# Two fused transformer layers: the gate products on 64 rows, and four moves in loads, out-projection, turned tiles and the first sum

### Which function is being tuned?

```python
# first layer: norm of the input, projection, and the norm of the attention output
h = rms_norm(x, attn_pre_g); proj = h @ w_in                    # 1024 x 2304
y_a = rms_norm(y_a, swa_out_g)                                  # over 512 channels
mix = concat([y_a, y_b]); x = x + rms_norm(mix @ w_out, attn_post_g)
# second layer: gates of the recurrence, 16 blocks of 64 channels
xb = x.reshape(B, S, 16, 64)
r = sigmoid(einsum('bsgi,gij->bsgj', xb, w_a) + b_a)
i = sigmoid(einsum('bsgi,gij->bsgj', xb, w_x) + b_x)
a = exp(-8 * r * softplus(-lam)); b_in = sqrt(1 - a * a) * (i * x)
```

### What was edited?

Five edits. The first weight panel comes in one load, two of the input's loads change queues, the input's chunk is converted before the panel, and panel 2's rest is computed by VectorE after the sum of squares. Four of the out-projection's last tiles are worked on ahead of chunk 7. In turn_all the last token tile is turned for chunks 0 to 3 before chunk 4. The squares of the first four attention tiles are added by VectorE, and one product sums them a little later. The gate weights of r and i share one 128x128 tile per channel block: a product reads 64 rows and gives both gates of a block, one in each half of the output's partitions; ScalarE reads the halves apart, and the bias of i is swapped to match.

```diff
-LO_ON_DVE = [True] * 2 + [False] * (NPANELS - 2)
+LO_ON_DVE = [True] * 3 + [False] * (NPANELS - 3)
...
-        RGW = at("RGW", [P, 2, 8, P], 0)
+        RGW = at("RGW", [P, 8, P], 0)
...
+        FIRST_TILES = [(0, 4), (0, 5), (0, 6), (1, 4)]
...
-            for q in range(3):
-                piece = slice(512 * q, 512 * q + 512 if q < 2 else 2048)
-                sp.dma_start(RAW[:, 0, piece], panels[0][:, piece]).then_inc(raw_in[0] if q == 2 else first_in[q], 16)
-            sp.dma_start(XT[:, 4:6, :], xT_chunks(2)).then_inc(loaded_x[2], 16)
+            sp.dma_start(RAW[:, 0, :], panels[0]).then_inc(raw_in[0], 16)
+            for k in (2, 3):
+                sp.dma_start(XT[:, 2 * k:2 * k + 2, :], xT_chunks(k)).then_inc(loaded_x[k], 16)
...
-                turn_back(norm, y, 4, (0, 1, 2))
+                pe.wait_ge(once("tok_factor"), 4 * TURN[norm] + 4)
+                for c in range(4):
+                    turn_back(norm, y, c, (3,))
+                turn_back(norm, y, 4, range(NB))
                 last_out()
-                turn_back(norm, y, 5, (0, 1, 2))
-                pe.wait_ge(once("tok_factor"), 4 * TURN[norm] + 4)
-                for c in range(6):
-                    turn_back(norm, y, c, (3,))
+                turn_back(norm, y, 5, range(NB))
...
-            keep_warm(16)
+            keep_warm(18)
...
-                for c in tiles:
-                    pe.wait_ge(once("mix_sq"), c + 1)
-                    mm = pe.matmul(PX[:, 3 if k < 3 else 1, :], O512[:] if k == 0 else O128[:], MSQ[:, c, :], start=(c == tiles[0]),
-                                   stop=(c == tiles[-1]))
-                mm.then_inc(once("mix_sum"), 1)
+                pe.matmul(PX[:, 3 if k < 3 else 1, :], O128[:] if k else O512[:], MSQ[:, 3 + k if k else 0, :], start=True,
+                          stop=True).then_inc(once("mix_sum"), 1)
...
+                if w == 19:
+                    mix_sums(0)
                 att_turn(w)
...
-                if w >= 18 and w % NB == 2:
+                if w >= 22 and w % NB == 2:
                     mix_sums((w - 18) // NB)
...
-            high_chunk(7, range(4)).then_inc(panel_done, 1)
             p = FIRST["out1"][0] + 3
             pe.wait_ge(w_lo, p + 1)
+            pe.wait_ge(evac, p - 1)
+            for t, c in FIRST_TILES:
+                out_pass(PX[:, (0, 2)[t], :], p, t, c, 4)
+            high_chunk(7, range(4)).then_inc(panel_done, 1)
...
                 for m in range(2):
-                    pe.matmul(PX[:, m, :], RGW[:, 0, 2 * t + m, :], XC[:, t % 2, m, :], start=True, stop=True)
-                    mm = pe.matmul(PX[:, 2 + m, :], RGW[:, 1, 2 * t + m, :], XC[:, t % 2, m, :], start=True, stop=True)
+                    for h in range(2):
+                        rows = slice(h * HD, (h + 1) * HD)
+                        mm = pe.matmul(PX[:, 2 * m + h, :], RGW[rows, 2 * t + m, :], XC[rows, t % 2, m, :], start=True, stop=True)
...
                 for m in range(2):
-                    step_(act.activation(r_[:, m, :], PX[:, m, :], ACT.Tanh, bias=HALF_B[:, 2 * t + m:2 * t + m + 1], scale=0.5))
+                    for h in range(2):
+                        rows = slice(h * HD, (h + 1) * HD)
+                        step_(act.activation(r_[rows, m, :], PX[rows, 2 * m + h, :], ACT.Tanh,
+                                             bias=HALF_B[rows, 2 * t + m:2 * t + m + 1], scale=0.5))
...
                 for m in range(2):
-                    ins = act.activation(i_[:, m, :], PX[:, 2 + m, :], ACT.Tanh,
-                                         bias=HALF_B[:, 8 + 2 * t + m:8 + 2 * t + m + 1], scale=0.5)
+                    for h in range(2):
+                        rows, other = slice(h * HD, (h + 1) * HD), slice((1 - h) * HD, (2 - h) * HD)
+                        ins = act.activation(i_[rows, m, :], PX[other, 2 * m + h, :], ACT.Tanh,
+                                             bias=HALF_B[other, 8 + 2 * t + m:8 + 2 * t + m + 1], scale=0.5)
...
+            dve.wait_ge(loaded_c, 16)
+            split("x1_split", "x1_hi", XT, "attn_pre", tiles=(0, 1))
             for k in range(2):
                 dve.wait_ge(once("first_hi"), k + 1)
...
             add_pairs("n1", SQ1, 3)
+            lo(0, 3)
...
+                if w == 18:
+                    dve.wait_ge(once("mix_sq"), 4)
+                    link(dve.tensor_tensor(MSQ[:, 0:2, :], MSQ[:, 0:2, :], MSQ[:, 2:4, :], ALU.add))
+                    dve.tensor_tensor(MSQ[:, 0, :], MSQ[:, 0, :], MSQ[:, 1, :], ALU.add).then_inc(once("mix_acc"), 1)
```

More of the change, by code:

```diff
@@ L235, in build @@
         loaded_lam = sem("loaded_lam")
-        first_in = [sem("first_in0"), sem("first_in1")]
         loaded_c = sem("loaded_c")
@@ L607, in mix_sums @@
             def mix_sums(k):
-                tiles = range(4) if k == 0 else [3 + k]
                 if k == 0:
@@ L611, in mix_sums @@
                     pe.wait_ge(once("v_copied"), 5)
+                    pe.wait_ge(once("mix_acc"), 1)
                 else:
                     pe.wait_ge(once("mix_r"), k)
+                    pe.wait_ge(once("mix_sq"), k + 4)
                 if k == 3:
                     pe.wait_ge(once("low_out"), 6)
-                for c in tiles:
-                    pe.wait_ge(once("mix_sq"), c + 1)
-                    mm = pe.matmul(PX[:, 3 if k < 3 else 1, :], O512[:] if k == 0 else O128[:], MSQ[:, c, :], start=(c == tiles[0]),
-                                   stop=(c == tiles[-1]))
-                mm.then_inc(once("mix_sum"), 1)
+                pe.matmul(PX[:, 3 if k < 3 else 1, :], O128[:] if k else O512[:], MSQ[:, 3 + k if k else 0, :], start=True,
+                          stop=True).then_inc(once("mix_sum"), 1)
             def diff_pv(h):
@@ L667, in _ @@
             high_chunk(6, range(4))
-            high_chunk(7, range(4)).then_inc(panel_done, 1)
             p = FIRST["out1"][0] + 3
             pe.wait_ge(w_lo, p + 1)
+            pe.wait_ge(evac, p - 1)
+            for t, c in FIRST_TILES:
+                out_pass(PX[:, (0, 2)[t], :], p, t, c, 4)
+            high_chunk(7, range(4)).then_inc(panel_done, 1)
             for t in range(NB):
-                if t == 1:
-                    pe.wait_ge(evac, p - 1)
                 if t == 3:
@@ L677, in _ @@
                 for c in range(4, DC):
-                    mm = out_pass(o, p, t, c, 4)
+                    if (t, c) not in FIRST_TILES:
+                        mm = out_pass(o, p, t, c, 4)
                 mm.then_inc(once("y1_tile") if t < 3 else panel_done, 1)
@@ L985, in _ @@
             act.dma_start(COL[:], cols_in).then_inc(loaded_c, 16)
-            for k in (0, 1, 3):
+            for k in (0, 1):
                 act.dma_start(XT[:, 2 * k:2 * k + 2, :], xT_chunks(k)).then_inc(loaded_x[k], 16)
+            act.wait_ge(loaded_c, 16)
             for k in range(4):
[L989 to L997, removed]
                 act.wait_ge(loaded_x[k], 16)
@@ L1000, in _ @@
                     act.activation(XH[:, c, :], XT[:, c, :], ACT.Copy, scale=col("attn_pre", c)).then_inc(once("x1_hi"), 1)
+                if k == 0:
+                    act.wait_ge(raw_in[0], 16)
+                    for q in range(2):
+                        act.activation(WH[:, 0, 2 * q:2 * q + 2, :].rearrange("p a b -> p (a b)"),
+                                       RAW[:, 0, 512 * q:512 * q + 512], ACT.Copy).then_inc(once("first_hi"), 1)
+                if k == 1:
+                    act.activation(WH[:, 0, 4:8, :].rearrange("p a b -> p (a b)"), RAW[:, 0, 1024:2048], ACT.Copy).then_inc(w_hi, 1)
             squares("n1", SQ1, XT, (0,))
@@ L1424, in _ @@
                     .then_inc(once("first_lo"), 1)
-                if k == 0:
-                    dve.wait_ge(loaded_c, 16)
-                split("x1_split", "x1_hi", XT, "attn_pre", tiles=(2 * k, 2 * k + 1))
+            split("x1_split", "x1_hi", XT, "attn_pre", tiles=(2, 3))
             dve.wait_ge(w_hi, 1)
@@ L2144 @@
         cols(twice(a["idx_ln_gain_2"])), cols(twice(a["idx_ln_bias_2"])),
-        *[cols(a["conv_w_2"][k]) for k in range(4)], cols(a["conv_b_2"]), cols(a["b_rg_a_2"]), cols(a["b_rg_x_2"]),
+        *[cols(a["conv_w_2"][k]) for k in range(4)], cols(a["conv_b_2"]), cols(a["b_rg_a_2"]), cols(a["b_rg_x_2"].reshape(8, 2, 64)[:, ::-1].reshape(1024)),
         cols(a["lru_lambda_2"]), cols(a["final_norm_gain_2"]), sink], 1)
@@ L2148 @@
     lamv = np.broadcast_to(lamv[None], (128, 4, 64))
-    rgw = np.zeros((128, 2, 8, 128), np.float32)
+    rgw = np.zeros((128, 8, 128), np.float32)
     for k, name in enumerate(("w_rg_a_2", "w_rg_x_2")):
@@ L2152 @@
         for m in range(2):
-            rgw[64 * m:64 * m + 64, k, :, 64 * m:64 * m + 64] = w[:, m].transpose(1, 0, 2)
+            f = 64 * (k ^ m)
+            rgw[64 * m:64 * m + 64, :, f:f + 64] = w[:, m].transpose(1, 0, 2)
     uk = a["w_uk_2"].transpose(1, 0, 2)
```

### What did one profiled run look like?

How to read it: one execution, slowest core, us unless ns; L and a number is a source line. 1 busy time by engine, 2 the same in 40 slices (tenths; PEclk the granted TensorE clock), 3 DMA queues, 4 the chain that set the end, 5 groups by cost and what they waited for, 6 DMA issues and landing times. The chain is left out here.

```text
span 1319.9 us, 16064 instructions
## 1 busy us (share of the span) xinstructions
PE 1294.5 (98%) x5964; PEld 1018.0 (77%) x5964; DVE 850.3 (64%) x1477; ACT 579.3 (44%) x892; POOL 218.5 (17%) x173
## 2 busy tenths in 40 slices
PE   7999999999999999999999999999999999999997
PEld 5777667888888888888888877787778866667886
DVE  6555764898888378837873375788886355552243
ACT  5344766544443134313432355324573246663332
POOL 2333121000000000000000013440005411124551
PEclk9999999999999999999999999999999999999999
DMA  6211111122222322232222231322122210002421
GB/s 206 92 65 53 44 64 64 65 96 95 96 95 96 101 95 98 97 111 95 100 97 100 96 129 64 128 96 96 65 99 92 96 64 33 33 33 89 163 83 64
DMA packets 18139, 117.01 MB, mean 89 GB/s; under 512 B 1952, under 2 KB 2208, under 8 KB 5024
## 3 DMA queue, kind: packets, MB, share of 16 engines
q1 hardware_dynamic: 16256, 107.62, 23.2%
q10 hardware_dynamic: 1824, 8.59, 1.8%
HBM read 112.01 MB, written 4.19 MB: 88 GB/s over the span
## 5 line engine op out<-in xcount | busy, mean ns | idle before, releaser
L334 POOL TENSOR_TENSOR WL<-RAW,WH 128x512 fp32r<-128x512 f32 x160 | 215.3, 1377 | 1077.2 <-ACT WH L923 1077.2
L360 PE MATMUL PG<-XH,WH 128*128 128x512 f32 x928 | 368.7, 397 | 6.2 <-DVE XL L1653 2.7
L361 PE MATMUL PG<-XL,WH 128*128 128x512 f32 x928 | 362.3, 390 | 0.0
L362 PE MATMUL PG<-XH,WL 128*128 128x512 f32 x928 | 362.2, 390 | 0.0
L923 ACT ACTIVATE WH<-RAW 128x2048 fp32r<-128x2048 f32 x99 | 189.5, 1914 | 335.9 <-PE PG L362 214.5
L360 PEld LDWEIGHTS PG<-XH,WH 128*128 128x128 f32 x928 | 174.6, 188 | 48.3 <-issue 10.5
L361 PEld LDWEIGHTS PG<-XL,WH 128*128 128x128 f32 x928 | 174.8, 188 | 37.3 <-issue 2.3
L362 PEld LDWEIGHTS PG<-XH,WL 128*128 128x128 f32 x928 | 174.6, 188 | 36.6
L1381 DVE TENSOR_TENSOR WL<-RAW,WH 128x2048 fp32r<-128x2048 f32 x59 | 135.0, 2288 | 56.7 <-ACT WH L923 56.5
L1125 ACT ACTIVATE Z<-Z 128x512 f32<-128x512 f32 x32 | 20.3, 633 | 164.7 <-DVE Z L1704 164.7
L1688 DVE TENSOR_TENSOR U<-PG,R 128x1024 f32<-128x1024 f32 x32 | 39.1, 1223 | 49.9 <-PE PG L362 46.0
(11 more groups left out here) (325 smaller groups left out, 2112.7 us busy)
## 6 DMA issues: line engine op xcount, KB each, us to landing
RAW<-panels SPq DMA_DIRECT2D x99, 1024.0 KB, 4.7
x_spill<-XT ACTq DMA_DIRECT2D x1, 2048.0 KB, 6.6
XT<-x_spill ACTq DMA_DIRECT2D x1, 2048.0 KB, 8.1
out<-OT SPq DMA_DIRECT2D x8, 256.0 KB, 2.0
XT<-xT ACTq DMA_DIRECT2D x3, 512.0 KB, 9.5
RGW<-rgw ACTq DMA_DIRECT2D x1, 1024.0 KB, 4.8
RAW<-panels SPq DMA_DIRECT2D x2, 256.0 KB, 4.8
RAW<-panels SPq DMA_DIRECT2D x1, 512.0 KB, 7.9
```

What stands on the lines that cost most here:

```text
L334: ins = pool.tensor_tensor(WL[:, s].rearrange("p a b -> p (a b)")[:, piece], RAW[:, s, piece], WH[:, s].rearrange("p a b -> p (a b)")[:, p ...
L360: pe.matmul(o, WH[:, s, c, ms], xh[:, c, :], start=(c == 0), stop=False)
L361: pe.matmul(o, WH[:, s, c, ms], xl[:, c, :], start=False, stop=False)
L362: mm = pe.matmul(o, WL[:, s, c, ms], xh[:, c, :], start=False, stop=(c == DC - 1))
```

### How fast was the old version?

| | |
|---|---|
| median of 3 runs | 1321.17 us (1320.16 to 1321.57) |
| the profiled execution's own time, its span | 1322.0 us, 1319.9 us |
| TensorE matmuls, busy | 1294.5 us (98%), 5964 instructions |
| VectorE, ScalarE, GpSimd, busy | 850.3, 579.3, 218.5 us |
| granted TensorE clock from 26 to 45 us, and from 250 to 1010 us | 0.91, 1.00 |
| start to start of two 512-column matmuls of a panel, as a rule | 0.23 us |
| the same just after the waits that end at 28.6 and 212.5 us | 0.43 us |

### Did it help?

Change in run time: -0.4%.

The kernel after the change takes 1316.10 us (median of 6 runs, 1314.73 to 1316.46), the kernel before 1321.37 us (6 runs, 1320.16 to 1322.19). The ratio is 0.996, with a 95% interval of 0.995 to 0.997: 5.3 us less, where 19 were forecast. The profiled execution was the fastest of the six (1314.73 us, span 1312.7 us).

The account below looks back on a forecast made before the run. It took TensorE to set the time, its matmuls filling 1294.5 of 1319.9 us. Gains of 6.5 + 2.6 + 3.7 + 2.2 + 4.0 = 19.0 us led to a forecast of 1302.5 us, range 1299 to 1308.

Parts of the forecast that it names:

- the gates: Recurrent gate products: two overlapping pairs of 64-row products take about 2.0 us instead of 3.67; four passes give back 6.5 us.
- the first sum: Sum of the attention tiles' squares: four products took 3.60 us, one remains, VectorE adds in idle time; 2.6 us less.
- the last chunk: Out-projection's last chunk: twelve matmuls fill the 2.3 us wait for XL, and slow matmuls behind it go; 3.7 us.
- The start: Kernel start: wait for the sum falls from 3.4 to about 1.3 us, most half-clock stretch goes; 4.0 us net.
- the joined first load: First weight panel's load at the start: may cost some of that gain, with no size of its own given.
- turned tiles: Turning of the last token tile: first turned tile leaves about 1.1 us earlier, two waits nearly close; 2.2 us.
- The way to the other side: Gates: halves do not overlap, longer tanh chain makes TensorE wait some 4 us a pass; about 1326 us, slower 0.02.

### Why was the prediction wrong?

It forecast 1302.5 us (1299 to 1308); the kernel takes 1316.1 us. The direction was right, the size was over three times too large. The main cause is that it counted TensorE's freed time as gained without asking who makes what TensorE consumes next. Three of the five edits (the gates, the first sum, the last chunk) moved TensorE up to another engine that had been just in time, and TensorE waits there. In the gates its own pass fell from 25.21 to 23.90 us, while the round of the work that feeds it, through VectorE and ScalarE, took 25.28 us before and 25.67 us after. The two largest misses are the gates, 4.7 us of the 6.5, and the first sum, which cost 1.1 us instead of giving 2.6. (The 19.0 us, taken from 1321.2, give 1302.2 and not the 1302.5 written; it changes nothing.)

- **The gates, forecast 6.5 us, gained 1.85 us.** That two 64-row products run beside each other was right: a pass of TensorE fell from 25.21 to 23.90 us, a little less than forecast (1.3 us instead of 1.6). The block of gate products, up to the next panel's second matmul, went from 3.67 to 2.41 us, 1.5 times. The Trainium skill (TensorEngine Tiling (Array Packing), Theoretical Speedup) gives up to 2 times for a dimension of 64 or less; the traces stay within it. The step that failed is that "VectorE has perhaps 1 to 2 us of slack a pass" and that the added work would "stay hidden". VectorE's round, from scan to scan, was 25.28 us before, as long as TensorE's pass, so there was no slack. VectorE was idle for 3.8 us of it, but nearly all of that was waiting for ScalarE in a chain of work that goes from one to the other. With two of the convolution's three shifted taps left out of VectorE's work, and all of ScalarE's tanh kept, the passes were 23.90 us, the waits were gone, and the stretch of the gates was 3.5 us shorter than after the change; the whole freed time arrived. With full-height tanh again, four a pass instead of eight, the round was back at 25.28 us from 25.67 us and the stretch 1.6 us shorter, 0.4 in the third pass and 1.2 in the fourth, and a wait of 1.06 us for VectorE in the third was left. So the round through VectorE is the limit inside the passes, and ScalarE's doubled tanh makes it 0.4 us longer and costs 1.2 us at the end.
- **The first sum, forecast 2.6 us, lost 1.1 us.** Three of the four products were taken away as said. But the 3.5 us of the four had covered a wait: VectorE waited 3.2 us for ScalarE's exponentials, then computed the probabilities and only then copied out the PROJ tile that TensorE needs, until 141.63 us. Without the sums TensorE waits 2.34 us for it, and matmuls after the wait start 0.43 us apart for a while, 1.4 us more. The step that failed is to take the sum for time on the path to the end, when a wait stood hidden behind it. With the copy-out placed ahead of the probabilities the wait was 0.41 us and the stretch 3.3 us shorter; with VectorE's two additions left out the wait stayed at 2.34 us, so they are not its cause.
- **The start, forecast 4.0 us, gained 1.43 us.** The part about GpSimd was right: with panel 2's rest moved and the old loads kept, the wait for the sum of squares was 1.34 us instead of 3.37, without slow matmuls behind it, and the start gained 3.4 us. The additions show the cause: one of 128x1024 that ran beside GpSimd took 2.33 us and the last, of 128x512, 1.64 us, against 1.22 and 0.69 us without GpSimd. By the Trainium skill (SBUF — State Buffer, Who interferes with whom) a VectorE instruction with two SBUF inputs contends with a GpSimd instruction that reads SBUF; the traces agree, with 2.33 us against 1.22 us for the same addition. The term that failed is the joined first load: the prediction said that it may cost some, but its two gains, 2.1 us of the wait and most of 1.8 us of slow matmuls, come to 3.9 us at most, so a net of 4.0 put it at nothing. The new loads and conversions took 2.0 us back. The first product came at 13.55 us instead of 9.88 us. By the two traces 1.2 us of this is the input, for which ScalarE waits until 9.35 us instead of 8.15 us; 1.3 us is ScalarE's table load of 1.28 us, which now stands behind that wait (before, it ran at 2.92 us while ScalarE had nothing else to do); and 1.2 us is the first panel, which is converted after the input. What each of the edits to loads and order costs was not tried one by one. The Trainium skill (ScalarE: Activation LUTs, What ACT_TABLE_LOAD costs) has about 1283 ns for such a load and a drain of about 1380 ns besides. The trace agrees on the load with 1.28 us and shows no drain: the next instruction starts at 10.64 us, as the load ends, and a load between two different functions, at 33.47 us, stands between an instruction that ends at 33.46 us and one that starts at 34.77 us.
- **Last chunk and turned tiles, forecast 5.9 us, gained 5.3 us.** This part held in the main. The twelve matmuls filled the 2.29 us wait and the slow stretch went, but the last chunk gave 2.7 us and not 3.7: here too TensorE met the next engine, with 1.31 us of waiting for the first diagonal that holds the norm's factors, a term that the prediction did not have. The earlier turning gave 1.44 and 1.09 us, a little more than the 2.2 us forecast.
- **The way to the other side.** It named a longer tanh chain that makes TensorE wait, but only together with gate halves that do not overlap, at 4 us a pass and a chance of 0.02. What happened is milder: the halves overlap, and 3.4 of the 5.2 us that the four passes free are not kept, mostly for waits.

What stays open: the profiled execution gained 7.2 us, the medians 5.3 us. It was the fastest of its six, and the profiled one of before was slower than its median by 0.6 us. Part of the scatter is the start: the five kernels with the new loads reached the first attention piece between 48.67 and 50.16 us, and the one at 48.67 had five matmul starts 0.43 us apart behind its first product, the one at 50.16 twelve. The rest was not followed up. Both repairs that worked, the old loads and the moved copy-out, were tried one at a time and not together.

### What carries over to other kernels?

When one engine is full, compare its time per pass with the round of each engine that feeds it, from one instruction to the same one a pass later: a round that is equal has no slack, even if its engine is only 85% busy and the full engine never waits for it. The idle 15% can be waits for a third engine inside the same round, as here for ScalarE. Before taking filler work away, look up when the next input of the full engine is written and when the engine would get there without the filler; the difference is the wait that appears (here 141.63 less 139.27, 2.4 us, and 2.34 us were measured). And changes bundled together are to be summed from their stretches, each against its own start and end, since here the gains of three (6.7 us in the profiled execution, at the start, the last chunk and the turned tiles) hid two that gave 0.75 us together.

### What did the runs show of the hardware?

- **A clock that falls after some waits and not after others of the same length.** After TensorE's wait of 2.34 to 2.35 us in the attention stage the matmuls started 0.43 us apart in the kernel after the change (granted clock 0.89 from 136 to 152 us, that is a part of it at 1.2 instead of 2.4 GHz), and so in three others, at once or a few matmuls later; after the same 2.34 us with the additions left out they started 0.23 us apart (1.00). It is worth 1.4 us. Of the five executions of that last kernel two, the traced one among them, took 1313.1 and 1313.2 us at a mean granted clock of 0.997, and three took 1315.7 to 1316.1 us at 0.994, so it may differ between executions of one kernel. After waits of 0.4 to 1.4 us no slow matmul was seen in any of the eight traces, nor behind the first product of the three kernels with the old loads, which waited 2.08 to 2.65 us; behind that of the five with the new loads, 4.81 to 5.61 us, there were some in all five. The rows of the windows view for the two kernels (stretch: length, busy time of PE, PEld, DVE, ACT, POOL, granted clock, DMA share, GB/s), after the change first:

```profile
136.00:152.00 16.00, 13.66 (x57) 9.38 (x55) 10.26 (x25) 11.58 (x25) 5.04 (x4) 0.89 0.19 66
```

```profile
136.00:152.00 16.00, 13.66 (x61) 8.91 (x60) 10.14 (x25) 11.49 (x25) 5.03 (x4) 1.00 0.19 66
```

- **Half the partitions cost ScalarE the same.** A tanh over 64x512 took 0.68 us, one over 128x512 also 0.67 to 0.68 us, so splitting each in two more than doubled the time: 2.79 us for four of them in a row against 1.24 to 1.27 us for two.
